# Top-k jobs of a gather-bound kernel, cut by head and moved to other groups of rows

### What is the reference?

```python
def peer_ffn(h, wq, sub_keys, u, v):          # T = 256 tokens, two tiles of 128
    def block(start):
        xb = lax.dynamic_slice_in_dim(ht, start, PEER_BLOCK, axis=0)
        q = (xb @ wq).reshape(PEER_BLOCK, PEER_HEADS, 2, PEER_HALF)          # 8 heads
        s = jnp.einsum('thpd,hpnd->thpn', q, sub_keys).astype(jnp.float32)   # 128 keys a side
        s1, i1 = lax.top_k(s[:, :, 0], PEER_TOPK)                            # 16 of 128
        s2, i2 = lax.top_k(s[:, :, 1], PEER_TOPK)
        cand = (s1[..., :, None] + s2[..., None, :]).reshape(PEER_BLOCK, PEER_HEADS, PEER_TOPK * PEER_TOPK)
        cand_id = (i1[..., :, None] * N_KEYS + i2[..., None, :]).reshape(PEER_BLOCK, PEER_HEADS, PEER_TOPK * PEER_TOPK)
        top, pos = lax.top_k(cand, PEER_TOPK)                                # 16 of 256
        eid = jnp.take_along_axis(cand_id, pos, axis=-1).reshape(PEER_BLOCK, PEER_HEADS * PEER_TOPK)
        g = jax.nn.softmax(top, axis=-1).reshape(PEER_BLOCK, PEER_HEADS * PEER_TOPK).astype(xb.dtype)
        act = jax.nn.gelu(jnp.einsum('td,ted->te', xb, u[eid]))              # 128 experts a token
        return jnp.einsum('te,ted->td', g * act, v[eid])

for l in range(DEPTH_2):
    h = h + mixer(rmsnorm(h, mix_norm[l]))
    h = h + memory_cross_attn(rmsnorm(h, xattn_norm[l]), ...)
    h = h + peer_ffn(rmsnorm(h, peer_norm[l]), ...)
return rmsnorm(h, final_norm)
```

### What was edited?

Each job's lists, heads and keys are done for one head after the other, each head behind another group. The exponential and the gates get tables of their own (`EXPS_AT`, `GATES_AT`). The jobs of pass 0 now stand seven groups apart. Job 1 of pass 2 starts at group 3 instead of 1, so that the norm that opens layer 1 of tile 1 comes ahead of it; job 1 of pass 3 starts at group 2 instead of 1. The final norm of tile 0 runs after group 23 of the last pass instead of after group 3. Job 0 ahead of passes 2 and 3 keeps both heads together, and so does each exponential and each `top_gates`.

```diff
--- before.py
+++ after.py
@@ -65,9 +65,29 @@
 CHAINS = [(l, t) for l in range(2) for t in range(2)]
 
 
-LISTS_AT = [{6: (0, 1), 14: (0, 2), 22: (0, 3), 28: (1, 0), 34: (1, 1), 41: (1, 2), 48: (1, 3)}, {},
-            {1: (2, 1), 6: (2, 2), 21: (2, 3)}, {1: (3, 1), 14: (3, 2), 28: (3, 3)}]
-HEADS_AT = [{g + 4: job for g, job in LISTS_AT[0].items()}, {}, {4: (2, 1), 10: (2, 2), 38: (2, 3)}, {4: (3, 1), 18: (3, 2), 32: (3, 3)}]
+LISTS_AT, HEADS_AT, EXPS_AT, KEYS_AT, GATES_AT = ([{} for _ in range(4)] for _ in range(5))
+
+
+def place_job(p, c, n, lists, heads, keys=None):
+
+    keys = keys or heads + 3
+    for h in range(2):
+        LISTS_AT[p][lists + h] = c, n, (h,)
+        HEADS_AT[p][heads + h] = c, n, (h,)
+        KEYS_AT[p][keys + h] = c, n, (h,)
+    EXPS_AT[p][heads + 2] = c, n
+    GATES_AT[p][keys + 2] = c, n
+
+
+place_job(0, 0, 1, 6, 8, 10)
+for _i, _job in enumerate(((0, 2), (0, 3), (1, 0), (1, 1), (1, 2), (1, 3))):
+    place_job(0, *_job, 14 + 7 * _i, 16 + 7 * _i)
+place_job(2, 2, 1, 3, 5)
+place_job(2, 2, 2, 11, 16)
+place_job(2, 2, 3, 21, 36)
+place_job(3, 3, 1, 2, 4)
+place_job(3, 3, 2, 14, 17)
+place_job(3, 3, 3, 27, 30)
 
 
 ADDED_IN = [(), (*range(3, 13), *range(34, 58)), range(40, 58), ()]
@@ -1636,8 +1656,8 @@
                         act.wait_ge(rows_done, m - DIAGS + 1)
                     act.activation(diag[:, m % DIAGS, :], ident, ACT.Copy, scale=p_w[:, j:j + 1])\
                         .then_inc(S_("diag_ready"), 1)
-                if g in HEADS_AT[c]:
-                    top_exp(*HEADS_AT[c][g])
+                if g in EXPS_AT[c]:
+                    top_exp(*EXPS_AT[c][g])
 
             def top_exp(c, n):
 
@@ -2530,14 +2550,14 @@
                     v.wait_ge(S_("weight_ready"), added(n + 1))
                     stt(X[:, t, :], rows[slot][:, D:2 * D], p_w[:, j:j + 1], X[:, t, :], ALU.mult, ALU.add, "row_added")
                 work = p_work[CHAINS[min(c + 1, 3)][0]]
-                if g - 3 in HEADS_AT[c]:
-                    top_gates(*HEADS_AT[c][g - 3])
-                if g - 1 in HEADS_AT[c]:
-                    top_keys(*HEADS_AT[c][g - 1], work)
+                if g in GATES_AT[c]:
+                    top_gates(*GATES_AT[c][g])
+                if g in KEYS_AT[c]:
+                    top_keys(*KEYS_AT[c][g], work)
                 if g in LISTS_AT[c]:
                     top_lists(*LISTS_AT[c][g])
-                if g + 1 in HEADS_AT[c]:
-                    top_heads(*HEADS_AT[c][g + 1], work)
+                if g in HEADS_AT[c]:
+                    top_heads(*HEADS_AT[c][g], work)
 
             def feed(n=1):
 
@@ -2741,8 +2761,8 @@
                 norm1(1, 6, 1)
                 for h in range(2):
                     top_lists(0, 0, (h,))
-                    top_heads(0, 0, p_work[0], (h,))
-                    top_keys(0, 0, p_work[0], (h,))
+                    top_heads(0, 0, (h,), p_work[0])
+                    top_keys(0, 0, (h,), p_work[0])
                 top_gates(0, 0)
                 lead(0)
                 feed()
@@ -2773,7 +2793,7 @@
                 step(v.tensor_copy(p_i16[:, b0 + js[0]:b0 + js[-1] + 1, :], p_idx[:, js[0]:js[-1] + 1, :]),
                      "lists_ready" if 1 in heads else None)
 
-            def top_heads(c, n, work, heads=(0, 1)):
+            def top_heads(c, n, heads, work):
 
                 h0, those = 2 * n, slice(heads[0], heads[-1] + 1)
                 v16 = p_v16.rearrange("p (h a) k -> p h a k", a=2)[:, h0:h0 + 2][:, those]
@@ -2790,7 +2810,7 @@
 
                 return p_g[:, CHAINS[c][1], 2 * PK * n:2 * PK * (n + 1)].rearrange("p (h k) -> p h k", h=2)
 
-            def top_keys(c, n, work, heads=(0, 1)):
+            def top_keys(c, n, heads, work):
 
                 t, n_top, k0 = CHAINS[c][1], len(heads) * PK, heads[0] * PK
                 here, those = slice(k0, k0 + n_top), slice(heads[0], heads[-1] + 1)
@@ -2827,8 +2847,8 @@
                 norm1(c, 9, t)
                 feed(4)
                 top_lists(c, 0)
-                top_heads(c, 0, p_work[1])
-                top_keys(c, 0, p_work[1])
+                top_heads(c, 0, (0, 1), p_work[1])
+                top_keys(c, 0, (0, 1), p_work[1])
                 feed()
                 top_gates(c, 0)
                 feed()
@@ -2847,7 +2867,7 @@
                 lead(c)
                 add_rows(c - 1)
                 feed()
-            feed(2)
+            feed(22)
             norm1(3, 10, 0, "final_ready")
             drain()
             add_rows(3)

```

### What does the profiler show before the change?

The page is one execution under the profiler, slowest core; times in us unless marked ns, Lnnn a source line. Parts: engine busy times, 40 slices in busy tenths (PEclk is TensorE's granted clock), DMA queues, the critical chain, the costliest instruction groups (busy, mean ns, idle before and its releaser), DMA issues.

```text
span 2316.2 us, 25022 instructions
## 1 busy us (share of the span) xinstructions
PE 2031.3 (88%) x8348; PEld 1266.5 (55%) x8348; DVE 1502.3 (65%) x3789; ACT 766.5 (33%) x1771; POOL 926.2 (40%) x688
## 2 busy tenths in 40 slices
PE   7999999999998999997779987869999878777776
PEld 4855589878776555442346554624565546332322
DVE  5777523144324678986777776868876667877655
ACT  2323244344131333333333332233324322333332
POOL 2721368776421333343433333233323332444442
PEclk9999999999999999999989999989999989999999
DMA  8556455555425999999999999999999999999996
GB/s 317 217 190 213 163 184 193 196 197 201 145 101 172 424 422 415 423 388 420 423 419 393 420 422 421 415 413 390 423 388 388 377 420 367 398 416 422 409 425 292
DMA packets 139761, 777.34 MB, mean 336 GB/s; under 512 B 15512, under 2 KB 17688, under 8 KB 73072
## 3 DMA queue, kind: packets, MB, share of 16 engines
q0 software_dynamic: 79248, 559.83, 59.0%
q1 hardware_dynamic: 60240, 215.86, 25.1%
q10 hardware_dynamic: 144, 0.05, 0.0%
HBM read 774.62 MB, written 1.06 MB: 335 GB/s over the span
## 4 chain that ended last, share of the span: by engine, by line
PE 48%; DMA 23%; DVE 22%; ACT 4%; issue 2%; POOL 1%; SPq 0%; DVEq 0%; ACTq 0%; POOLq 0%
PE banks L955 15%; PE banks L844 15%; DMA rows_c<-in_uv,p_eid 10%; PE banks L992 7%; DMA rows_b<-in_uv,p_eid 5%; DMA arena<-in_uv,p_eid 5%; DMA W<-in_weights 3%; PE banks L1201 2%; DVE rows_b L2518 2%; DVE arena L2518 2%; DVE rows_c L2518 2%; DVE arena L2031 2%; PE banks L1431 2%; ACT arena L1628 1%; DVE arena L2287 1%
## 5 line engine op out<-in xcount | busy, mean ns | idle before, releaser
L955 PE MATMUL banks<-arena 128*128 128x512 f32 x712 | 348.5, 627 | 95.7 <-ACT arena L1637 95.6
L791 POOL DMA_INDIRECT arena<-in_uv,p_eid x192 | 221.9, 1156 | 492.4 <-PE banks L955 396.8
L724 POOL TENSOR_TENSOR W_lo<-W,W_hi 128x1024 fp32r<-128x1024 f32 x131 | 324.1, 2483 | 175.9 <-ACT W_hi L1575 126.9
L955 PE MATMUL banks<-rows_b,arena 128*128 128x512 f32 x668 | 326.2, 628 | 55.7 <-ACT arena L1637 55.7
L791 POOL DMA_INDIRECT rows_b<-in_uv,p_eid x192 | 211.3, 1101 | 307.9 <-PE banks L955 235.3
L1626 ACT ACTIVATE arena<-arena 128x2 f32<-128x2 f32 x256 | 52.0, 203 | 842.4 <-DVE arena L2037 841.8
L2518 DVE SCALAR_TENSOR_TENSOR rows_b<-rows_b,H 128x1024 f32<-128x1024 f32 x192 | 232.7, 1224 | 109.1 <-DMA rows_b<-in_uv,p_eid 107.4
L2518 DVE SCALAR_TENSOR_TENSOR arena<-arena,H 128x1024 f32<-128x1024 f32 x192 | 232.9, 1225 | 93.2 <-DMA arena<-in_uv,p_eid 89.7
L955 PEld LDWEIGHTS banks<-arena 128*128 128x128 f32 x712 | 133.9, 198 | 270.6 <-issue 145.2
L955 PE MATMUL banks<-rows_c,arena 128*128 128x512 f32 x460 | 225.0, 632 | 51.7 <-ACT arena L1637 51.5
L955 PEld LDWEIGHTS banks<-rows_b,arena 128*128 128x128 f32 x668 | 129.6, 200 | 229.5 <-issue 146.7
(11 more groups left out here) (315 smaller groups left out, 3059.0 us busy)
## 6 DMA issues: line engine op xcount, KB each, us to landing
W<-in_weights SPq DMA_DIRECT2D x384, 512.0 KB, 6.9
sum_in<-in_sums POOLq DMA_DIRECT2D x24, 512.0 KB, 5.0
gain<-in_rows SPq DMA_DIRECT2D x7, 512.0 KB, 12.5
gain<-in_rows POOLq DMA_DIRECT2D x6, 512.0 KB, 5.2
arena<-in_keys SPq DMA_DIRECT2D x3, 1024.0 KB, 8.8
arena<-in_uv,p_eid POOLq DMA_INDIRECT x192, 11.9
rows_b<-in_uv,p_eid POOLq DMA_INDIRECT x192, 12.4
arena<-in_rows POOLq DMA_DIRECT2D x1, 2048.0 KB, 14.4
```

The lines of the kernel that those rows point to most:

```text
L724: po.tensor_tensor(W_lo[:, slot, :], W[:, (PARTS * n + part) % RAW_RING, :], W_hi[:, slot, :].bitcast(F32), ALU.subtract).then_inc(S_("lo_ ...
L791: po.indirect_dma_start(rows[slot], None, io[f"uv{l}"], bass.IndirectOffsetOnAxis(ap=p_eid[:, t, j:j + 1], axis=0))\
L955: mm = pe.matmul(banks[:, plan.bank(f"p_v{c}", b), :], diag[:, m % DIAGS, :], rows[slot][:, D + b * BLK:D + (b + 1) * BLK], start=j == 0, ...
```

### What were the times without the change?

| | |
|---|---|
| median of 3 runs | 2313.67 us (2312.22 to 2321.39) |
| span of the profiled execution | 2316.2 us |
| busy PE / DVE / ACT / POOL | 2031.3 / 1502.3 / 766.5 / 926.2 us |
| DMA queue of the gathers | 559.83 MB, 59.0% of 16 engines' span |
| indirect gathers | 512, issued from 741.0 to 2287.3 us |
| POOL idle before a gather, until PE had used a buffer | 852.5 us, 411 times |
| POOL idle before a gather, until DVE had | 83.7 us, 24 times |

### What was expected?

From 741 us on the kernel was taken as bound by the gathers. Of some 10 us in dips six come back and two are lost again in pass 0: 2313.7 - 6 + 2 = 2309.7 us, range 2298 to 2320 us.

### Did it help?

The kernel needs nearly the same time, 0.36% more.

The kernel after takes 2322.02 us (median of 18 runs), the kernel before 2312.72 us in as many: a ratio of 1.0036 with a 95% interval of 1.0023 to 1.0049. It is slower by about 8 us (by the ratio; the two medians lie 9.3 us apart).

The account below looks back on a forecast made before the run.

Parts of the forecast that it names:

- the time can fall only where GB/s dips, so the dips of pass 2 are all that has to be counted there: Passes 2 and 3: time falls only where late DVE makes GB/s dip; some 10 us counted, six expected back.
- a term of 2 us for pass 0: Pass 0: of the six us expected back, two are lost again to its longer jobs.
- the cut adds about 33 us, out of DVE's idle time: 13 jobs cut by heads: each pays about 2.5 us of DVE time, 33 us, mostly out of its idle time.
- pass 0 is the risk, and takes 2 us: Pass 0: a job by heads takes 17.8 us, DVE idles some 18 us in seven groups; two us lost.
- strongest way to a slower kernel: Pass 0: half of the 17.5 us added by seven jobs shows, about 2318 us; chance of slower by over 0.5%: 0.16.
- more in pass 2: Pass 2: as much again showing there, on top of pass 0's loss, would make the time 2326 us.
- the dips of pass 3 can be filled: Pass 3: dip at 2010 us lost 2.8 us at a two-head job; the moved final norm frees 1.3 us beside it.
- the dip at 1820 us is a matter of two heads in one job: 1820 to 1830 us: 2.3 us lost at a top-k job of two heads, DVE busy 9.55 of 10 us.
- the gap where pass 2 opens stays, since job 0 is not cut; the opening norm only moves: End of pass 1, where pass 2 opens: the gap stays with job 0 uncut; the opening norm only moves; no size given.

### Why was the prediction wrong?

The prediction was 2309.7 us, 4 us faster than before, with a range of 2298 to 2320 us. Measured were 2322.02 us, slower than before by 0.36% (0.23% to 0.49%), about 8 us.

**The main cause.** The change moves job 2 of pass 2 (one of the top-k jobs, its `top_heads` and `top_keys`) from groups 9 and 11 to groups 16, 17, 19 and 20 (its lists go from group 6 to 11 and 12). In groups 14 to 21 the same engine, DVE, also does the level steps of layer 1's recurrence, four operations of 0.7 us behind every group, so that a group takes it 5.8 us without any job, where the gathers of two rows alone need 4.9 us. With one head's `top_heads` in it a group took 9.0 us. Groups 14 to 22 took 63.3 us for 52.1 us before, the eight buffers were given back late, and the gathers fell to 300, 252, 242 and 226 GB/s in the windows from 1660 to 1700 us, for 426, 424, 332 and 383 before. The chain can be read in the waits of after, 1650 to 1700 us (us in total, times, longest us) ...

```profile
ACT arena L1646 <- DVE arena L2057: 36.2, 6, 7.4
POOL arena L811 <- PE banks L975: 23.6, 6, 6.5
...
PE banks L975 <- ACT arena L1657: 10.2, 3, 3.5
```

... and in the same stretch before:

```profile
ACT arena L1626 <- DVE arena L2037: 30.4, 8, 9.1
...
PE banks L955 <- ACT arena L1637: 2.3, 4, 1.2
```

ACT waits for what DVE makes of its dot products (36.2 us of 50, for 30.4), PE for ACT's weights (10.2 us for 2.3), and POOL, which issues the gathers, for PE. POOL's waits alone tell nothing, as they add up to much the same in both. Moving this one job ahead of the level steps, with all cuts left in, brought the kernel from 1.0036 back to 0.9992 of the time before. Putting only this job there in the kernel before, uncut, made it slower by 0.38%. These two runs show the cause and its size.

**Step: the time can fall only where GB/s dips, so the dips of pass 2 are all that has to be counted there.** This is the step that failed. The prediction took the dips of GB/s as the list of places where DVE is late, and summed what they could give back. It priced no place that a job was moved to: its sum had a term of 2 us for pass 0 and none for pass 2, where the change in pass 2 alone cost 0.44%, about 10 us. In the windows before, 1650 to 1680 us had no dip (424, 426, 424 GB/s), but DVE was busy for 9.55, 9.59 and 9.66 of 10 us. That stretch was full and not yet costing time. The gathers' own queue shows why, before ...

```profile
q0 software_dynamic: 1746, 12.71, 101.0%
```

... and after, both 1650 to 1680 us (packets, MB, share of 16 engines):

```profile
q0 software_dynamic: 1333, 9.71, 82.3%
```

A row of 128 x 8 KB is 1.05 MB. In 30 us before, 12.1 rows landed, while DVE at 5.8 us for a group took 10.3: transfers issued earlier filled the gap, and this works only as long as some are left. After, 9.3 rows landed and the share fell to 82.3%, so the stock seems to have run out. (The sum of rows is worked out; that the stock of issued gathers is what carried it is an inference from these numbers.) By groups: heads of 2 x 3.2 us, keys of 2 x 3.0 us and gates of 0.6 us of job 2 went into groups 14 to 21, and one head of job 3's lists, 2.3 us less than both heads, went out of them: 10.7 us more work by the timeline (DVE's busy time in these groups rose from 47.5 to 57.0 us), and these groups became 11.2 us longer. Here, where DVE was full, added work showed one to one. In the two traces 3.5 us of it came back in groups 22 to 64, nearly all of it by group 32 (64.1 us for 67.2 us).

**Step: the cut adds about 33 us, out of DVE's idle time.** The size was right: DVE's busy time rose by 32.7 us, in 169 more instructions. Part of an operation's time does not shrink with it: one of 512 elements a partition took 0.69 us, one of 256 elements 0.42 to 0.43 us, so two halves cost 0.16 us more than a whole. The Trainium skill, "VectorE: DVE Perf Modes", section "The TRN2 errata", states (N + 151) / 0.96 ns for an fp32 `tensor_tensor` add of N elements, which is 691 ns for 512, and worked out by the same formula, an estimate, 424 ns for 256. This trace agrees with both. But "out of idle time" holds only together with the spreading. With all jobs cut and none moved the kernel was 0.48% slower, with pass 0 longer by 5.2 us and pass 3 by 5.5 us. DVE's busy time in pass 0 was the same in that kernel as in the kernel after (300 us for 283 before), and there the pass was 0.4 us longer.

**Step: pass 0 is the risk, and takes 2 us.** With pass 0 of the change alone the ratio was 1.0007 (0.9991 to 1.0022), and pass 0 took 362.9 us for 362.3. That can't tell 2 us from none. With the jobs seven groups apart there was room: the prediction had reckoned 18 us of DVE's idle time in 42 us for 17.8 us of job. Seven groups there take only 39.6 us, but in the kernel after DVE still was idle for 63 of the 363 us of pass 0 (79 of 362 before). As the strongest way to a slower kernel it was the wrong pass; the "more in pass 2" was named only as an addition to it, without the groups it would come from. That the loss of 8 us has the size that was given to that way is luck: it came from another place.

**Step: the dips of pass 3 can be filled.** Right by the traces. The window at 2010 us has 427 GB/s for 303 before, and pass 3 is 5.0 us shorter in the kernel after, 4.1 us with pass 3 of the change alone. The timed runs of that kernel can't confirm it (0.9995, 0.998 to 1.001). Of this gain it wasn't tried how much is the jobs' and how much the later final norm's.

**Step: the dip at 1820 us is a matter of two heads in one job.** Wrong. It was one of the two dips on which the gain was built, and with the job cut by head 1810 to 1830 us lost 4.3 us for 5.0 us before. The dip follows a stretch of 13 us, from 1797.7 to 1810.7 us before, in which DVE did no dot product. It was idle for 8.1 us of it, as in its fixed order the next step waits for the dense work on PE (6.7 us) and then on ACT (1.4 us):

```profile
1804.99 0.69 DVE L2582 TENSOR_TENSOR X<-banks,X 128x512 f32<-128x512 f32 x1 [6.73 <-PE banks L992]
```

From the first dot product of this group (38) to that of the next took 15.3 us before, after and in each of the six other kernels tried, cut or not. The cut leaves this stretch as it was, and after it came the dip in both. How much of the dip is the wait's and how much that of the `top_keys` right behind it is not shown.

**Step: the gap where pass 2 opens stays, since job 0 is not cut; the opening norm only moves.** Wrong in part. Job 1 of pass 2 used to stand at group 1, right behind the opening, ahead of layer 1's norm. Without it there the first six groups took 36.7 us for 41.8 before. Every kernel tried that has the change in pass 2 shows this (36.5 to 36.7), and no other does (41.6 and more). By group 14 only 2.6 us of the 5.1 were left. Much of the 5.1 us is work that was only put off: job 1's `top_keys` (both heads take some 4.5 us in one block) and one head's `top_heads` now lie behind group 5. So it is no gain of that size for the pass.

The sum, by the two traces: pass 2 is -2.6 + 11.2 - 3.5 = +5.1 us, pass 3 -5.0 us, pass 0 +0.4 us and pass 1 +0.8 us: +1.3 us together, where the timed runs say 8. Two single executions can't settle a difference of this size: the profiled execution of after took 2316.42 us, 5.6 us less than the median of its runs, and the span of before's, 2316.2 us, is longer than its median of 2312.72 us. The kernel with pass 2 alone changed had pass 2 longer by 10.1 us in its trace, five more than the kernel after, with 63.0 us in groups 14 to 22 as well; the difference lies in groups 22 to 64 (289.1 against 284.2 us). How much of the loss comes back there differs between these two executions, and what decides it is left open.

### What carries over to other kernels?

Before work is moved to a new place in a fixed order, price the place: count there what the engine already does in each turn of the loop, and compare it with the time that the bound resource needs for one turn. A window with no dip is no proof of room: here an engine that was busy for 9.6 of 10 us in three windows in a row took fewer rows than landed, with no dip to show for it, and 10.7 us of work added there made the stretch 11.2 us longer. A dip is no proof that the work beside it makes it, either: look at what ended the idle time ahead of it. Cutting a block in pieces and spreading the pieces are two changes. Here the first alone cost 0.48%, and with the second in pass 0 it cost nothing that could be measured there, so test each alone. The Trainium skill, "Perfetto Trace Analysis", section "Optimization Strategy", says of kernels with several regimes, between which the most contended engine changes, that interleaving these may help; here the regimes were already interleaved, and putting two DVE-heavy ones into the same groups made these 11.2 us longer.

### What was not expected of the hardware?

Executions of the same instructions differ by 7.8 us (742.7 to 750.5 us) in the part ahead of the first gathered row, as much as the effect studied; these are the traces of eight kernels, before, after and six variants, none of which changes anything in that part. Pass 1, which none changed either, repeated better, within 425.6 to 427.4 us. Pass 2 lay between the two: it took 437.2 to 440.4 us in the three of them that left its code alone.
